# Six of eight low-rank projections moved from ahead of the RWKV recurrence into its first rounds, three latent tiles into its last

## What was changed

Of the eight low-rank tiles, only tiles 0 and 1 of column 12 stay ahead of the rounds. `LATE_ZL` puts the other six into rounds -13, -11, -8, -6, -3 and 2: projection, scaling and mixing at the end of that round, the tanh ("bent", "gated") at the end of the next. They use buffers of their own (`lpm`, `lzt`, `lth`), laid over the fourth and fifth buffers of `RA`, `AQ` and `NQ`. The waits for all eight tiles are replaced by waits for the tile that is read. The three projections of the first query latent tile (`latent(j)`) move from the latents' stage to the recurrence's last rounds, into banks 0 to 2: one behind the last output product of the states, one behind the last `gv` product, one behind the last `pg` product. The latents' stage starts with the second tile, and the copies of the first remain in it.

```diff
+LATE_ZL = {-13: (12, 2), -11: (12, 3), -8: (13, 0), -6: (13, 1), -3: (13, 2), 2: (13, 3)}
 class Ticks:
...
         mw = Mem(nc, "rw", ys0, m.at)
         self.wl = [mw.new(f"wl{i}", 1024, BF16) for i in range(2)]
         self.y1 = [m.new(f"y1{i}", 512, F32) for i in range(2)]
+        self.RA, self.AQ, self.NQ = [], [], []
         self.Bt, self.Kt, self.vb, self.N = (m.new(n, 512, BF16) for n in ("Bt", "Kt", "vb", "N"))
-        self.RA = [m.new(f"RA{i}", 1024, BF16) for i in range(5)]
-        self.AQ = [m.new(f"AQ{i}", 1024, BF16) for i in range(5)]
-        self.NQ = [m.new(f"NQ{i}", 1024, BF16) for i in range(5)]
+        late = []
+        for name in ("RA", "AQ", "NQ"):
+            t = [m.new(f"{name}{i}", 1024, BF16) for i in range(3)]
+            late.append(m.at)
+            t += [m.new(f"{name}{i}", 1024, BF16) for i in range(3, 5)]
+            {"RA": self.RA, "AQ": self.AQ, "NQ": self.NQ}[name].extend(t)
+        self.lpm = [Mem(nc, f"z{i}", a, a + 4096).new("lpm", 513, F32) for i, a in enumerate(late[:2])]
+        mw = Mem(nc, "z2", late[2], late[2] + 4096)
+        self.lzt, self.lth = (mw.new(n, 512, F32) for n in ("lz", "lth"))
         self.vt = [m.new(f"vt{i}", 512, BF16) for i in range(5)]
...
         self.R_all = Ring("all", B)
         self.R_m = Ring("m", B[3:8])
         self.R_y = Ring("y", B[1:3])
+        self.R_l = Ring("l", B[0:3])
+        self.R_lt = [Ring(f"lt{b}", B[3:8] + B[0:3]) for b in range(NB)]
         self.R_s = Ring("s", B[0:4])
         self.R_o = Ring("o", B[4:6])
...
             ys = (n // 8, n % 8) if (G - 29) % 3 == 0 and 0 <= n < 64 else None
             post = {step: [(q, h) for q in range(8) for h in range(2) if G - 50 - 24 * q == (when if q < 7 else LAST_POST[step])[h]] for step, when in POST.items()}
-            yield front, early, level, chain, ys, post
...
                     if j > 0:
                         e.wait_ge(*at("z", k, b, j - 1))
-                    else:
-                        e.wait_ge(*at("lcar", b, 13, 3))
                     if tt == 0:
                         e.memset(self.pm[k][:, 0:1], 0.0).then_inc(*inc("rwkv_pool", ("pc", k) + u))
                     else:
...
             ins.then_inc(*inc("rwkv_pe", key))
-        for ci in (12, 13):
-            w = self.wl[ci - 12][:].rearrange("p (c n) -> p c n", c=8)
-            e.wait_ge(*at("wl", b, ci))
-            for tt in range(4):
-                project(w, tt, ("zl", b, ci, tt))
-        for front, early, level, chain, ys, post in self.rounds():
+        def lowrank(ci, tt):
+            if tt == 0:
+                e.wait_ge(*at("wl", b, ci))
+            project(self.wl[ci - 12][:].rearrange("p (c n) -> p c n", c=8), tt, ("zl", b, ci, tt))
+        def latent(j):
+            pt = self.R_l.take(("lat", b, 0, 0, j))
+            if j == 0:
+                e.wait_ge(*at("w_cq", b))
+                e.wait_ge(*at("tmp", b, 7, 7))
+            else:
+                for h in range(2):
+                    e.wait_ge(*at("free", "y", ("yb", b, 7, h)))
+            wl = self.wlat[0][:].rearrange("p (c n) -> p c n", c=8)
+            for c in range(8):
+                ins = e.matmul(out=pt[:, :], lhsT=wl[:, c, j * 128:(j + 1) * 128], rhs=hTv[:, c, 0:512], start=c == 0, stop=c == 7)
+            ins.then_inc(*inc("rwkv_pe", ("lat", b, 0, 0, j)))
+        for tt in range(2):
+            lowrank(12, tt)
+        for front, early, level, chain, ys, post, zl in self.rounds():
             if level is not None and level[1] % 2 == 0:
                 i, k = level[0], level[1] // 2
                 u = (b, i)
...
                 hp = 2 * g + h
                 sl = slice(tt * 512, (tt + 1) * 512)
                 if o == -14:
-                    if j == 0:
-                        e.wait_ge(*at("WAt", b, 3))
-                        e.wait_ge(*at("WAa", b, 3))
+                    if h == 0 and g == 0:
+                        e.wait_ge(*at("WAt", b, tt))
+                        e.wait_ge(*at("WAa", b, tt))
                         e.wait_ge(*at("lora"))
                     hs = slice(hp * 128, (hp + 1) * 128)
                     for name, p in (("pw", H[0]), ("pa", H[1])):
...
                     for p in H:
                         ins = e.matmul(out=Y[p, s], lhsT=self.U[n % 4][p, hs], rhs=NQ[p, c, 64:128], start=False, stop=True)
                 ins.then_inc(*inc("rwkv_pe", ("y", b, q, c)))
+            if ys == (7, 7):
+                latent(0)
+            if zl[0] is not None:
+                lowrank(*zl[0])
             for q, h in post["gv"]:
                 k = (b, q, h)
                 pt = self.take(e, R, ("gv",) + k)
                 k = (b, q, h)
                 hp, tt = 2 * (q // 4) + h, q % 4
                 pt = self.take(e, R, ("pg",) + k)
+                e.wait_ge(*at("SG", b, tt))
                 e.matmul(out=pt[:, :], lhsT=self.gup[:, hp * 128:hp * 128 + 128], rhs=self.SG[:, tt * 512:(tt + 1) * 512], start=True, stop=True).then_inc(*inc("rwkv_pe", ("pg",) + k))
+            if (7, 1) in post["gv"]:
+                latent(1)
+            if (7, 1) in post["pg"]:
+                latent(2)
     def act_rwkv(self, e, b):
         inc, at, R, RY = self.T.inc, self.T.at, self.R_m, self.R_y
...
         def done(*steps):
             return inc("rwkv_act", *steps)
-        for ci in (12, 13):
-            pm, z = (self.pm[0], self.zr) if ci == 12 else (self.pm[1], self.zk)
-            for tt in range(4):
-                k = (b, ci, tt)
-                e.wait_ge(*at("zl", *k))
+        def shifted(ci, tt):
+            e.wait_ge(*at("zl", b, ci, tt))
+            e.wait_ge(*at("lcar", b, ci, tt - 1))
+            e.activation(out=self.lpm[ci - 12][:, 1:513], in_=R.bank(("zl", b, ci, tt))[:, :], func=AF.Copy, scale=mu[:, ci:ci + 1]).then_inc(*done(("pml", b, ci, tt)))
+        def bent(ci, tt):
+            e.wait_ge(*at("lz", b, ci, tt))
+            if ci == 12:
+                e.activation(out=self.WA[0:64, tt * 512:(tt + 1) * 512], in_=self.lzt[0:64, :], func=AF.Tanh).then_inc(*done(("WAt", b, tt)))
+            else:
                 if tt > 0:
-                    e.wait_ge(*at("lcar", b, ci, tt - 1))
-                e.activation(out=pm[:, 1:513], in_=R.bank(("zl",) + k)[:, :], func=AF.Copy, scale=mu[:, ci:ci + 1]).then_inc(*done(("pml",) + k))
-                e.wait_ge(*at("lz", *k))
-                if ci == 12:
-                    e.activation(out=self.WA[0:64, tt * 512:(tt + 1) * 512], in_=z[0:64, :], func=AF.Tanh).then_inc(*done(("WAt", b, tt)))
-                else:
-                    if tt > 0:
-                        e.wait_ge(*at("SG", b, tt - 1))
-                    e.activation(out=self.KK[:], in_=z[:], func=AF.Tanh, scale=0.5).then_inc(*done(("sgt", b, tt)))
-        for front, early, level, chain, ys, post in self.rounds():
+                    e.wait_ge(*at("SG", b, tt - 1))
+                e.activation(out=self.lth[:], in_=self.lzt[:], func=AF.Tanh, scale=0.5).then_inc(*done(("sgt", b, tt)))
+        for tt in range(2):
+            shifted(12, tt)
+            bent(12, tt)
+        for front, early, level, chain, ys, post, zl in self.rounds():
             if front is not None:
                 j, o = front
                 u = (b, j)
...
                         e.wait_ge(*at("z", k, b, j - 1))
                         e.wait_ge(*at("car", k, b, j - 1))
-                    else:
-                        e.wait_ge(*at("lcar", b, 13, 3))
-                        e.wait_ge(*at("lz", b, 13, 3))
                     e.activation(out=self.pm[k][:, 1:513], in_=R.bank(("zp", k) + u)[:, :], func=AF.Copy, scale=mu[:, ci:ci + 1]).then_inc(*done(("pm", k) + u))
                 if o == -11:
                     e.wait_ge(*at("z", 1, *u))
...
                 e.activation(out=self.ys[h][:], in_=self.ys[h][:], func=AF.Exp, scale=-0.5).then_inc(*done(("gr",) + k))
+            if zl[1] is not None:
+                bent(*zl[1])
+            if zl[0] is not None:
+                shifted(*zl[0])
     def dve_rwkv(self, v, b):
...
             return inc("rwkv_dve", *steps)
+        def mixed(ci, tt):
+            k = (b, ci, tt)
+            pm = self.lpm[ci - 12]
+            v.wait_ge(*at("pml", *k))
+            v.wait_ge(*at("lcar", b, ci, tt - 1))
+            if (ci, tt) > (12, 0):
+                c0, t0 = (ci, tt - 1) if tt > 0 else (12, 3)
+                v.wait_ge(*(at("WAt", b, t0) if c0 == 12 else at("sgt", b, t0)))
+                v.wait_ge(*at("WAa", b, t0 if c0 == 12 else 3))
+            v.scalar_tensor_tensor(out=self.lzt[:], in0=R.bank(("zl",) + k)[:, :], scalar=omm[:, ci:ci + 1], in1=pm[:, 0:512], op0=ALU.mult, op1=ALU.add).then_inc(*done(("lz",) + k, ("free", "m", ("zl",) + k)))
+            v.wait_ge(*at("lz", *k))
+            v.tensor_copy(out=pm[:, 0:1], in_=pm[:, 512:513]).then_inc(*done(("lcar",) + k))
+            if ci == 12:
```

(59 more changed lines are left out.)

## The program it belongs to

```python
def rwkv7_mix(z_in, mu, w0, w_up, a0, a_up, g_up, k_k, k_a, r_k, gn_w, gn_b):
    z = z_in + (prev - z_in) * mu
    r, k, v, wd, ad, gd = jnp.split(z, ...)      # wd, ad: 64 columns each, gd: 128
    w_log = -jax.nn.softplus(-(w0 + jnp.tanh(wd) @ w_up)) - 0.5
    decay = jnp.exp(-jnp.exp(w_log))
    a = jax.nn.sigmoid(a0 + ad @ a_up)
    g = jax.nn.sigmoid(gd) @ g_up
    ...
    _, ys = lax.scan(step, s0, xs)               # state*w + sa kk*a + v k, over 2048 tokens
    ...                                          # group norm, bonus
    return y * g

h = rmsnorm(x, mix_norm_g)
cols = h @ w_in                                  # 1024 -> 4512
y_rw = rwkv7_mix(cols[:1792], ...)
y_mla = mla_mix(...)                             # q = rmsnorm(cols[1792:2176]) @ w_q_up, kv = rmsnorm(cols[2176:2432]) @ w_kv_up
x = x + (gate_rw * (y_rw @ w_brw) + gate_mla * (y_mla @ w_bml)) @ w_out
x = x + hier_moe(rmsnorm(x, ffn_norm_g), ...)    # 32 experts, two a token
out = rmsnorm(x, final_norm_g)
```

## The kernel as it stood

| | us |
|---|---|
| times of three runs | 2880.28, 2945.43, 3025.18 |
| median | 2945.43 |
| the profiled execution's own time | 2877.17 |
| its span, slowest core (all cores: 2832.7 to 2875.3) | 2875.3 |
| busy: TensorE / VectorE / ScalarE / GpSimd | 2199.4 / 1590.9 / 1594.2 / 829.8 |
| start of the first recurrence's first projection | 49.99 |
| start of the first latent projection after it | 542.90 |

### One profiled run, no edit

One profiled execution on the slowest core, in us unless ns is written; L12 is line 12 of the kernel. 1 busy time (PEld: TensorE's weight loads), 2 busy tenths in 40 slices (PEclk: granted clock), 3 DMA queues, 4 the chain that ended last, 5 costly groups with the idle time before them and its releaser, 6 DMA issues.

```text
span 2875.3 us, 71055 instructions; the slowest of 8 cores (2832.7 to 2875.3 us)
## 1 busy us (share of the span) xinstructions
PE 2199.4 (76%) x23276; PEld 1188.5 (41%) x23276; DVE 1590.9 (55%) x2816; ACT 1594.2 (55%) x2992; POOL 829.8 (29%) x1120
## 2 busy tenths in 40 slices
PE   5688887788889998587888678888999568888600
PEld 2355554333334455355454433333446434444300
DVE  5677776453424357676777545332345724444477
ACT  5667675368873344476676445887334424444433
POOL 3334342110001100143443201000108755555253
PEclk9889998699999998698899779999999779999855
DMA  8535332120016349143532212000535387767599
GB/s 173 73 64 91 69 61 50 24 29 8 6 34 105 34 141 229 37 76 61 83 61 54 43 24 29 8 6 32 66 31 173 143 288 262 245 218 240 175 320 314
DMA packets 174125, 300.44 MB, mean 104 GB/s; under 512 B 111689, under 2 KB 118809, under 8 KB 167504
## 3 DMA queue, kind: packets, MB, share of 16 engines
q0 software_dynamic: 128496, 174.66, 30.3%
q1 hardware_dynamic: 45280, 121.23, 12.0%
HBM read 409.84 MB, written 117.18 MB: 183 GB/s over the span
## 4 chain that ended last, share of the span: by engine, by line
PE 59%; issue 13%; DVE 10%; ACT 8%; DMA 7%; POOL 1%; DVEq 1%; another core or an unknown queue 1%; SPq 0%; ACTq 0%; POOLq 0%
PE ps L1548 8%; PE ps L744 7%; PE ps L1457 5%; PE ps L1446 4%; PE ps L1953 3%; PE ps L1632 3%; DMA e_XA<-x1s 3%; DMA e_W<-wbf,e_WI 3%; PE ps L1976 2%; PE ps L1259 2%; PE ps L1558 2%; PE ps L1553 2%; PE ps L1434 2%; ACT m_PT L1468 1%; PE ps L940 1%
## 5 line engine op out<-in xcount | busy, mean ns | idle before, releaser
L1468 ACT ACTIVATE m_PT<-ps 128x512 bf16<-128x512 f32 (+3 forms) x640 | 291.2, 539 | 52.6 <-PE ps L1448 29.8
L1457 PE MATMUL ps<-m_PT,m_V 128*128 128x512 bf16 (+3 forms) x640 | 226.0, 356 | 71.2 <-ACT m_PT L1468 55.3
L1548 PE MATMUL ps<-p_hT,gw_wg 128*128 128x512 bf16 x1024 | 236.1, 384 | 7.4 <-DVEq L470 7.4
L1446 PE MATMUL ps<-m_QT,m_KT 128*128 128x512 bf16 (+3 forms) x640 | 221.9, 354 | 0.1
L744 PE MATMUL ps<-p_hT,rk_wrkv 128*128 128x512 bf16 x768 | 212.7, 428 | 6.5 <-DVE r_zk L1084 5.0
L1953 PE MATMUL ps<-e_W,e_XT 128*128 128x512 bf16 x760 | 184.4, 386 | 21.9 <-DMA e_W<-wbf,e_WI 14.1
L1589 DVE SCALAR_TENSOR_TENSOR g_t<-g_t,ps 128x512 f32<-128x512 f32 x128 | 87.9, 688 | 202.0 <-PE ps L1553 184.0
L1576 ACT ACTIVATE g_t<-ps 128x512 f32<-128x512 f32 x128 | 76.5, 597 | 216.8 <-PE ps L1548 216.7
L1508 POOL DMA_DIRECT2D gw_wg<-w_in x16 | 14.3, 895 | 565.4 <-PE ps L1558 397.4
L2090 DVE CAST e_Y<-ps 128x512 bf16<-128x512 f32 x95 | 65.7, 692 | 187.6 <-PE ps L1976 106.9
L1548 PEld LDWEIGHTS ps<-p_hT,gw_wg 128*128 128x128 bf16 x1024 | 101.1, 99 | 131.5 <-issue 13.8
(11 more groups left out here) (345 smaller groups left out, 5795.1 us busy)
## 6 DMA issues: line engine op xcount, KB each, us to landing
wbf<-w_all POOLq DMA_DIRECT2D x32, 1536.0 KB, 11.7
ysd<-e_Y SPq DMA_DIRECT2D x95, 256.0 KB
n_x<-x SPq DMA_DIRECT2D x32, 512.0 KB, 9.6
g_x<-x SPq DMA_DIRECT2D x32, 512.0 KB, 5.7
x1s<-o_acc SPq DMA_DIRECT2D x32, 512.0 KB, 3.6
e_XA<-x1s SPq DMA_DIRECT2D x32, 512.0 KB
out<-f_OT SPq DMA_DIRECT2D x32, 512.0 KB
gw_wg<-w_in POOLq DMA_DIRECT2D x32, 256.0 KB, 5.0
```

Of the source, the lines that this page charges most:

```text
L1446: ins = e.matmul(out=pt[:, c0:512], lhsT=self.KTm[h % 2][:, kb * 128:(kb + 1) * 128], rhs=self.QT[h % 2][:, qt * 512 + c0:(qt + 1) * 512], ...
L1457: e.matmul(out=po[:, c0:512], lhsT=V[:, kb, h // 2, h % 2 * 64:h % 2 * 64 + 128], rhs=self.PT[n % NPT][:, c0:512], start=kb == 0, stop=kb ...
L1468: e.activation(out=self.PT[n % NPT][:, c0:512], in_=self.R_s.bank(("s", b, n))[:, c0:512], func=AF.Exp, scale=ATT_SCALE).then_inc(*inc("at ...
L1548: ins = e.matmul(out=pt[:, :], lhsT=w[:, c, :], rhs=hTv[:, c, sl], start=c == 0, stop=c == 7)
```

## On the chip

The kernel needs nearly the same time, 0.49% more.

Over ten runs each, the kernel before took 2870.66 us (median; 2859.03 to 3025.18) and the changed kernel 2888.05 us (2870.16 to 3033.09). The ratio is 1.0049, with a 95% interval of 1.0027 to 1.0072: slower by 8 to 21 us, where 24 us less were forecast. (Both kernels have single executions, of 2,945 us and more, in which the cores of a die ran at a lower clock; they count for the medians and their ranges and not for the ratio.) The profiled execution after took 2871.52 us, its slowest core's span 2869.9 us.

What follows compares the result with a forecast made beforehand. A ScalarE-VectorE loop was taken to bound the head, TensorE the latents; 17 us plus 7 us saved makes 24 us (0.8%), about 2855 us from the quickest runs, 2865 named as median, range open upward; within 2%: 0.90.

Steps and rivals of the forecast that it cites:

- a gain at the head of each recurrence: Head of the recurrence: tanh 14 us earlier less 5 to 6 us for pieces, 8 to 9 us an item, 17 in all.
- the first item's tanh starts 14 us earlier: Head of the recurrence: six of eight turns of 2.36 us go behind the tanh, about 14 us earlier at each item.
- a piece puts only 0.9 us on the path: First rounds: the rest of each moved piece fits into gaps; 0.9 us each on the path, 5 to 6 us an item.
- the latents in the tail bring 3 to 4 us an item: Recurrence's tail: three projections start earlier in TensorE's gap, and this arrives at the end; 3 to 4 us an item, 7 in all.
- the last latent projection ends 2 to 3 us past the old border: Recurrence's tail: projections need 2.4 us each or more; the last ends 2 to 3 us past the old stage border.
- The strongest way to the other side: Head and tail: each piece stretches the path by its whole length, the tail gains nothing; 2905 us. Slower at all: 0.04.

## Looking back

### Why the prediction was wrong

The forecast was 24 us less, for a gain at the head of each recurrence and a smaller one at its tail. The main cause of the outcome is that the moved work costs in the rounds what it had cost in front of them, so that nothing was gained there. With the six pieces (a piece is one moved low-rank tile: its projection, scaling, mixing and tanh) left out, the head, which is the time from the first low-rank mixing to the first step of the state chain, is 69.6 and 69.7 us (first and second batch item); with them in the rounds it is 84.4 and 85.2; with all eight tiles in front it is 85.9 and 82.3, and in the kernel before 84.6 and 81.8. Six pieces cost 14.8 and 15.5 us in the rounds, and 16.3 and 12.6 in front; putting them behind the first tanh had saved 14.0. That the kernel got slower, and not only no faster, comes mostly from the second item's state chain, for which the cause stays open (below).

- **That the first item's tanh starts 14 us earlier, six turns of 2.36 us: right.** It comes 5.0 us behind the first mixing in place of 19.0, in both batch items.
- **That a piece puts only 0.9 us on the path, as the rest fits into gaps: this is the step that failed, by its size.** Measured are 2.5 us a piece. The argument was that only one item is under way in those rounds and most of its steps wait for another engine. But gaps of that kind are the delay of a chain that goes through all engines in turn, and in queues that run in order each piece stands in that chain: the chain of waits runs through all six (core 0, first item), and the lead of 14.0 us at the first item's tanh was down to 1.0 and 0.2 us at the end of that item's preparation, where it was 13.9 and 13.5 with the pieces left out. With the projections kept and ScalarE's and VectorE's parts of the pieces left out, the head took 74.4 and 74.9 us: 5 us for six projections of 1.89 us, and 10 us for the two engines behind them. Putting only those two engines' parts one round later, so that they wait less for a projection, shortened the head by 2.7 and 5.9 us and the kernel to 0.9988 (0.9953 to 1.0023) of before, from 1.0049. So about 4 of the 15 us are waiting in order. That most of the rest is the work itself is argued from its lengths and not separated by a run: a piece takes 0.69 + 0.63 us on ScalarE and 0.75 + 0.15 + 0.42 on VectorE, more than 0.9 on either.
- **That the latents in the tail bring 3 to 4 us an item: too much.** Putting them back into their stage cost 0.8 and 2.3 us. In the kernel before the chain of waits had shown TensorE in front from the start of the latents, at 542.90 us, to 583.8, and from that it was read that what TensorE starts earlier arrives at the end. Another chain was as long: VectorE's 3.47 us memset, six angles and then the latents' scaling. From the recurrence's last output to the last of the first four normed latent tiles it took 46.5 and 46.8 us in the kernel before, and 46.8 and 46.5 with three projections fewer. A critical chain says what ended last, not by how much.
- **That the last latent projection ends 2 to 3 us past the old border: wrong too.** It ended 1.4 us before the recurrence's last output, and that output itself came earlier, 13.2 and 13.5 us behind the last step of the state chain in place of 14.5 and 14.4. The granted clock of TensorE had been 0.50 of full speed in that stretch (core 6), and was 0.79 with the projections in it (core 0); two fp32 products there took 0.93 us on the chain where four had taken 3.77.
- **Not foreseen: what the second item's state chain lost.** Its work is unchanged, but it took 397.6 us in place of 391.5, and 398.3 with all tiles in front again, so the pieces' place in the rounds isn't the cause. TensorE's idle time that nothing shown ends rose there by 6.9 us; its long stretches all stand at the same place in blocks of 256 instructions, and the change adds 46 waits to TensorE's stream. With 224 idle waits more (waits that are already met and only take up places), which bring that code back to within 13 places of its old position against the borders, the stretch took 393.4 us, but then the first head lost 4.6 us in the same way. With only the pieces' projections kept, which leaves that code within 7 places of its old position, it took 388.8 us. With 32 idle waits in the kernel before, the idle time there rose by 6.2 us and the length by 1.1 only. Placement, that is where the instructions stand against these borders, is the likeliest cause of these 6 us, and it isn't settled.
- **The strongest way to the other side** was a piece that stretches the path by its whole 1.89 + 2.36 us, giving 2905 us. The direction was right, and the measured price, 2.5 us a piece, is nearly halfway between that and the 0.9 us forecast. The median was 2888.05 us in place of the 2865 named, and the 24 us less came out as 8 to 21 us more.

In sum, from the profiles: heads -0.2 and +3.4 us, state chains +0.5 and +6.1, latents' stretches -0.5 and -1.8. That is +7.5 us, with a standard error of 4 over the cores, and lies just under the 8 to 21 us of the runs. If more was lost, it is in stages that the change doesn't touch or in the differences between cores, of which the slowest counts; this wasn't followed up.

### What to carry to other kernels

Idle time of in-order engines on a chain that passes through all of them isn't room: don't price a piece moved there below its longest share on one engine (here 1.89 us on TensorE; with the waits inside it the piece cost 2.5), and find the most that the move can bring by leaving the piece out before placing it. If it must be there, let each engine take its part of the piece a step later than its producer, behind its own item's work. And before counting on an earlier start of the engine that leads a stage, add up the next engine's own chain from the same border: if the two are equal, little is gained.

### What the runs showed of the hardware

Up to the end of the second recurrence TensorE's idle stretches of 0.6 to 7.3 us that no event shown ends all stand at the same place in blocks of 256 instructions of its stream, within 4 places: 102 of 102 in the kernel before, 116 of 116 in the changed one. About one block in eight or nine has one. In a state chain of 390 us such time, with short stretches included, makes 12 to 21 us. The place holds while the code moves: 32 or 224 met waits put ahead shifted which instruction is hit, and changed single heads and state chains by up to 5 us. The Trainium skill, "Runtime: NRT & Kernel Launch", section "Instruction fetch mechanics", says that an engine's instruction memory is refilled in blocks of 16 KiB, which are 256 instructions, and that crossing a boundary is mostly hidden. The spacing agrees with the traces; that these stretches are the refill isn't shown by a run. If they are, the cost isn't always hidden here, with 5.63 us at one border in the kernel before and 7.27 us at another in the change with 224 waits.

The granted clock in the recurrence's tail also came as a surprise. In the two windows below (kernel before, core 6; changed kernel, core 0) the columns are us, TensorE, weight load, VectorE, ScalarE and GpSimd busy, granted clock, DMA share and GB/s:

```profile
529.00:542.30 13.30, 6.35 (x39) 2.62 (x39) 6.19 (x10) 4.86 (x8) 0.40 (x1) 0.50 0.01 2
```

```profile
540.00:553.50 13.50, 10.93 (x75) 4.89 (x72) 6.76 (x12) 5.05 (x9) 0.40 (x1) 0.79 0.01 2
```

0.50 is the 1.2 GHz level throughout, 0.79 a mix of the two. The projections filled a TensorE that had been idle half of that time (6.35 us busy of 13.30, then 10.93 of 13.50), its granted clock was higher, and the short products beside them got faster. Averaged over the cores, the clock from the last step of the state chain to the recurrence's last output is 0.59 and 0.62 in the kernel before, 0.80 and 0.77 in the changed one, and 0.56 and 0.60 with the latents back in their stage, where that stretch takes 14.5 and 14.6 us again. This is about 1 us of what the move in the tail brought.
